# Another split of the index scores between the projections and the attention

**Trace summary.** One profiled execution on the slowest core, in us unless ns is written; L12 is line 12 of the kernel. 1 busy time (PEld: TensorE's weight loads), 2 busy tenths in 40 slices (PEclk: granted clock), 3 DMA queues, 4 the chain that ended last, 5 costly groups with the idle time before them and its releaser, 6 DMA issues.

```text
span 1728.4 us, 27094 instructions; the slowest of 8 cores (1709.2 to 1728.4 us)
## 1 busy us (share of the span) xinstructions
PE 1494.0 (86%) x9549; PEld 760.8 (44%) x9549; DVE 983.3 (57%) x1481; ACT 759.4 (44%) x1250; POOL 184.2 (11%) x186
## 2 busy tenths in 40 slices
PE   1389999999999999699999999958889999955787
PEld 1245555555555555364444445512224345522333
DVE  2153443544445432234579899788889954548734
ACT  2233333424333320104566766658876777610222
POOL 1000000000000000000000132200030210114430
PEclk9789999999999999799999999969999999967799
DMA  8962222132222113542224445150017203291282
GB/s 194 192 160 52 71 76 84 52 112 59 91 69 67 46 27 113 98 74 50 49 50 84 85 101 110 44 153 1 1 28 119 50 1 76 88 212 44 72 209 100
DMA packets 71365, 145.35 MB, mean 84 GB/s; under 512 B 29961, under 2 KB 47529, under 8 KB 62134
## 3 DMA queue, kind: packets, MB, share of 16 engines
q1 hardware_dynamic: 59474, 93.62, 18.0%
q0 software_dynamic: 11760, 50.01, 17.7%
HBM read 163.41 MB, written 30.20 MB: 112 GB/s over the span
## 4 chain that ended last, share of the span: by engine, by line
PE 45%; ACT 5%; DMA 3%; DVE 3%; issue 2%; POOL 0%; ACTq 0%; DVEq 0%; POOLq 0%; SPq 0%
PE ps L1160 17%; PE ps L1725 6%; PE ps L992 5%; PE ps L1313 3%; PE ps L1322 3%; PE ps L1323 3%; ACT ar L1014 3%; PE ps L1314 3%; PE ps L1005 2%; DMA big<-xk 2%; DMA big<-scr_a 1%; PE ps L1292 1%; PE ps L1171 1%; DVE sw L2039 1%; DVE ar L2019 0%
## 5 line engine op out<-in xcount | busy, mean ns | idle before, releaser
L1014 ACT ACTIVATE ar<-ps 128x1024 bf16<-128x1024 f32 x252 | 257.1, 1024 | 193.0 <-PE ps L992 190.8
L1160 PE MATMUL ps<-big 128*128 128x352 bf16 (+1 forms) x1920 | 315.5, 309 | 0.1
L497 PE MATMUL ps<-W_mv,hT 128*128 128x512 bf16 x1024 | 244.1, 394 | 0.0
L1160 PEld LDWEIGHTS ps<-big 128*128 128x128 bf16 x1920 | 170.1, 97 | 129.7 <-issue 57.8
L1361 ACT ACTIVATE ar<-ps 128x512 bf16<-128x512 f32 x288 | 171.6, 598 | 82.2 <-PE ps L1314 76.2
L1063 DVE TENSOR_SCALAR_CACHE_REDUCE ar<-ar,TH 128x4096 bf16<-128x4096 f32 (+2 forms) x54 | 203.4, 3766 | 4.6
L497 PEld LDWEIGHTS ps<-W_mv,hT 128*128 128x128 bf16 x1024 | 103.3, 101 | 116.9 <-issue 16.9
L992 PE MATMUL ps<-KIT,ar 64*128 64x512 bf16 x576 | 114.0, 392 | 23.8 <-ACT ar L1014 22.6
L1313 PE MATMUL ps<-QT,big 128*128 128x512 bf16 x288 | 111.3, 386 | 18.6 <-DMA big<-scr_a 13.9
L792 DVE SCALAR_TENSOR_TENSOR big<-big,ssq 128x2048 bf16<-128x2048 f32 (+1 forms) x33 | 77.4, 2345 | 76.6 <-ACT ssq L676 63.8
L1322 PE MATMUL ps<-ar,big 128*128 128x512 bf16 x288 | 110.1, 382 | 11.1 <-ACT ar L1368 11.0
(11 more groups left out here) (408 smaller groups left out, 1995.6 us busy)
## 6 DMA issues: line engine op xcount, KB each, us to landing
big<-xk SPq DMA_DIRECT2D x34, 1024.0 KB, 7.7
big<-w_own POOLq DMA_DIRECT2D x40, 512.0 KB, 5.3
big<-w_out POOLq DMA_DIRECT2D x3, 2048.0 KB, 38.7
W_mv<-w_mv POOLq DMA_DIRECT2D x2, 2048.0 KB, 22.5
scr_h<-hT SPq DMA_DIRECT2D x8, 512.0 KB, 5.3
big<-scr_h SPq DMA_DIRECT2D x4, 1024.0 KB, 11.5
ar<-scr_m SPq DMA_DIRECT2D x16, 256.0 KB, 4.3
scr_m<-ar SPq DMA_DIRECT2D x16, 256.0 KB, 2.9
```

The lines of the kernel that those rows point to most:

```text
L497: ins = e.matmul(out, lhsT=hT[:, c, hslot(s), :], rhs=wt[:, c, :], start=(c == 0), stop=(c == NCH - 1))
L1014: relu_a.then_inc(e.activation(Rb[:, R % 8, :, :], PS[:, b:b + 2, :], AF.Relu))
L1160: ins = e.matmul(bank_of(job)[:, 0:n], lhsT=Wu[:, u % NWU, c, :], rhs=hT2[:, c, t0:t0 + n], start=(c == 0), stop=(c == NCH - 1))
```

**Timings so far.**

| what | value |
|---|---|
| time, median of 3 | 1720.31 us (1719.16 to 1727.77) |
| the profiled execution | 1730.02 us |
| its span on the slowest core | 1728.4 us (all cores 1709.2 to 1728.4) |
| TensorE busy (PE) | 1494.0 us, 86% |
| VectorE busy (DVE) | 983.3 us, 57% |
| ScalarE busy (ACT) | 759.4 us, 44% |
| ReLU of ScalarE, L1014 | 257.1 us, 1024 ns each, x252 |
| own projection, L1160 | 315.5 us, x1920 |
| counting passes, L1063 and L1064 | 203.4 and 78.5 us |

**Reference program.**

```python
def indexer_scores(qi, ki, wi):
    s = jax.nn.relu(jnp.einsum('bqhd,bld->bqlh', qi.astype(jnp.float32), ki.astype(jnp.float32)))
    return jnp.einsum('bqlh,bqh->bql', s, wi.astype(jnp.float32)) * IDX_SCALE

def dsa_prompt(q, k, v, qi, ki, wi):
    ...
        scores = indexer_scores(qib, ki, wib)
        scores = jnp.where((key_pos[None, :] <= pos[:, None])[None], scores, -jnp.inf)
        _, idx = lax.top_k(scores, topk)
        valid = idx <= pos[None, :, None]
        return sparse_attend(qb, gather_rows(k, idx), gather_rows(v, idx), valid)
```

**Modification.** The first 72 steps R get 1 own matmul each instead of 5, steps 72 to 215 get 8, and the later ones 9 (before: 8 up to 143, then 10). 264 steps instead of 216 are done before the attention, the last 24 with every third attention step of part 0. VectorE takes three ReLUs of eight instead of four in the first 72 steps. Own units 30 to 39 go through slots 3 to 5 of the weight ring alone; the third search waits for own unit 29 and not for all of the own projection. The fourth search writes its throw-away output into a scratch and waits only before its mask. One cache-key buffer changes place, so two of the 8 gathers and one load of x (`load(1)`) are issued later, the latter just ahead of the load of the mLSTM states (CS).

```diff
                 def on_dve(R):
-                    return R < 72 and R % 2 == 1
+                    return R < 72 and R % 8 in (1, 3, 5)
...
+                NIDX = 264
 
                 def pair_bank(R):
-                    return 5 if R < 216 and R % 2 == 1 else 0
+                    return 5 if R < NIDX and R % 2 == 1 else 0
...
-                def select(e, w, p, extra):
+                def select(e, w, p, extra, scratch=None, mask_free=None):
...
-                    J = (mask_of(p)[:, 0:512 * ia], mask_of(p)[:, 512 * ia:4608])
+                    M = (mask_of(p)[:, 0:512 * ia], mask_of(p)[:, 512 * ia:4608])
+                    J = M if scratch is None else (scratch[:, 0:512 * ia], scratch[:, 512 * ia:4608])
...
+                    if mask_free is not None:
+                        w.wait_ge(*mask_free)
...
                     def own_until(R):
                         if R < 72:
-                            return 5 * (R + 1)
-                        if R < 144:
-                            return 360 + 8 * (R - 71)
-                        return min(NOWN_MM, 936 + 10 * (R - 143))
+                            return R + 1
+                        if R < 216:
+                            return 72 + 8 * (R - 71)
+                        return min(NOWN_MM, 1224 + 9 * (R - 215))
+
+                    def wu_slot(u):
+                        return u % NWU if u < 30 else 3 + u % 3
...
-                        for u in range(40 + NWU):
-                            w.wait_ge(pj_mm, NIW + 3 * (u - NWU + 1) if u >= NWU else 0)
-                            if 5 <= u < 40:
-                                wu_in[u % NWU].then_inc(e.dma_start(out=Wu[:, u % NWU, :, :], in_=w_own[u]), 16)
+                        for u in range(5, 40 + NWU):
                             if u - NWU >= 16:
                                 gate(u - NWU - 16)
+                            if u < 40:
+                                w.wait_ge(pj_mm, NIW + 3 * (WU_LAST[u] + 1) if WU_LAST[u] >= 0 else 0)
+                                wu_in[wu_slot(u)].then_inc(e.dma_start(out=Wu[:, wu_slot(u), :, :], in_=w_own[u]), 16)
...
-                        for R in range(216):
+                        for R in range(NIDX):
                             idx_pair(e, w, R)
...
-                                if q == 0:
-                                    R = 216 + n
+                                if q == 0 and n % 3 == 0:
+                                    R = NIDX + n // 3
                                     idx_pair(e, w, R)
-                                    if n >= 5 and n % 4 == 1:
+                                    if R % 4 == 1:
                                         idx_sums(e, w, (R - 5) // 4)
...
-                                for n in range(6):
+                                for n in range(5):
                                     index_keys(n)
                             if GRP[F] == 8:
                                 w.wait_ge(qk_mm, 144)
+                                index_keys(5)
+                                w.wait_ge(mk_w, 3)
                                 index_keys(6)
-                                w.wait_ge(mk_w, 3)
+                            if GRP[F] == 12:
+                                w.wait_ge(mk_w, 4)
                                 index_keys(7)
...
-                        w.wait_ge(pj_mm, NDV + 96)
+                        w.wait_ge(pj_mm, NIW + 3 * 30)
                         select(e, w, 2, True)
-                        w.wait_ge(qk_mm, 72)
-                        select(e, w, 3, False)
+                        select(e, w, 3, False, ar[:, 44032:48640], (qk_mm, 72))
...
-                    w.wait_ge(kT_mm, 24)
+                    w.wait_ge(kT_mm, 32)
                     load(1)
-                    w.wait_ge(kT_mm, 32)
                     w.wait_ge(qk_mm, 288)
                     cs_in.then_inc(e.dma_start(out=CS, in_=st_C.rearrange("s h (a p) d -> p (s h a) d", p=128)), 16)
```

More of the change, by code:

```diff
@@ L970, in on_dve @@
                 def on_dve(R):
-                    return R < 72 and R % 2 == 1
+                    return R < 72 and R % 8 in (1, 3, 5)
+                RELU_NTH = {}
+                for on in (True, False):
+                    for n, R in enumerate([R for R in range(288) if on_dve(R) == on]):
+                        RELU_NTH[R] = n + 1
+                NIDX = 264
                 def pair_bank(R):
-                    return 5 if R < 216 and R % 2 == 1 else 0
+                    return 5 if R < NIDX and R % 2 == 1 else 0
                 def relu_done(w, R):
[L977 to L980, removed]
+                    w.wait_ge(relu_d if on_dve(R) else relu_a, RELU_NTH[R])
                 def idx_pair(e, w, R):
@@ L987, in idx_pair @@
                         relu_done(w, R - 2)
-                    if R > 216:
+                    if R > NIDX:
                         relu_done(w, R - 1)
@@ L1070, in select @@
                     step(w, e.scalar_tensor_tensor(out=TH[:], in0=wk[:, NITER - 1, :], scalar=-0.5, in1=TH[:], op0=ALU.mult, op1=ALU.add))
-                    bs.then_inc(e.tensor_scalar(J[0], A[0], TH[:, 0:1], MASKED, op0=ALU.is_lt, op1=ALU.mult))
-                    mk_w.then_inc(e.tensor_scalar(J[1], A[1], TH[:, 1:2], MASKED, op0=ALU.is_lt, op1=ALU.mult))
+                    if mask_free is not None:
+                        w.wait_ge(*mask_free)
+                    bs.then_inc(e.tensor_scalar(M[0], A[0], TH[:, 0:1], MASKED, op0=ALU.is_lt, op1=ALU.mult))
+                    mk_w.then_inc(e.tensor_scalar(M[1], A[1], TH[:, 1:2], MASKED, op0=ALU.is_lt, op1=ALU.mult))
                 if True:
@@ L1094, in own_until @@
                         if R < 72:
-                            return 5 * (R + 1)
-                        if R < 144:
-                            return 360 + 8 * (R - 71)
-                        return min(NOWN_MM, 936 + 10 * (R - 143))
+                            return R + 1
[4 more added lines that the diff above has]
+                        return u % NWU if u < 30 else 3 + u % 3
+                    WU_LAST = {u: max([v for v in range(u) if wu_slot(v) == wu_slot(u)], default=-1) for u in range(40)}
+                    WU_NTH = {u: sum(1 for v in range(u + 1) if wu_slot(v) == wu_slot(u)) for u in range(40)}
                     def a_sync(e, w):
@@ L1157, in own_mm @@
                             if c == 0:
-                                w.wait_ge(wu_in[u % NWU], 16 * (u // NWU + 1))
+                                w.wait_ge(wu_in[wu_slot(u)], 16 * WU_NTH[u])
                                 free(job)
-                            ins = e.matmul(bank_of(job)[:, 0:n], lhsT=Wu[:, u % NWU, c, :], rhs=hT2[:, c, t0:t0 + n], start=(c == 0), stop=(c == NCH - 1))
+                            ins = e.matmul(bank_of(job)[:, 0:n], lhsT=Wu[:, wu_slot(u), c, :], rhs=hT2[:, c, t0:t0 + n], start=(c == 0), stop=(c == NCH - 1))
                             if c == NCH - 1:
@@ L1189, in a_tensor @@
                                 own_mm(8 + q // 48, q % 48 // 16, q % 16)
-                        idx_sums(e, w, 53)
                     def a_scalar(e, w):
@@ L1244, in a_vector @@
                         for m in range(9):
-                            for r in range(1, 8, 2):
+                            for r in (1, 3, 5):
                                 relu_dve(e, w, 8 * m + r)
@@ L1259, in build_program @@
                     ik_in = [sig("ik_in%d" % n, True) for n in range(8)]
-                    ikp = [KIT[:]] + [ar[:, o:o + 4096] for o in (0, 4096, 8192, 12288, 44032, 39424, 16384)]
+                    ikp = [KIT[:]] + [ar[:, o:o + 4096] for o in (0, 4096, 8192, 12288, 39424, 16384, 44032)]
                     qk_mm, eb_w, pv_mm, fin_a, fin_p = (sig(n) for n in ("qk_mm", "eb_w", "pv_mm", "fin_a", "fin_p"))
@@ L1282, in b_tensor @@
                         w.wait_ge(ev_a, 96)
-                        relu_done(w, 215)
+                        relu_done(w, NIDX - 1)
                         def turn_keys(n, q):
@@ L1389, in b_scalar @@
                             for n in range(72):
-                                if q == 0:
-                                    relu_act(e, w, 216 + n)
+                                if q == 0 and n % 3 == 0:
+                                    relu_act(e, w, NIDX + n // 3)
                                 if n + 2 < 72:
@@ L2126, in _ @@
                         w = Waits(e)
+                        b_sync(e, w)
                         a_sync(e, w)
-                        b_sync(e, w)
                         c_sync(e, w)
```

**Predicted.** TensorE was taken to set the pace up to the attention, ReLUs that of part 0's index steps. Stages summed to 495 us against 502; against those 7 us stood about 4 us behind the attention: 1718 us, range 1702 to 1733.

**Outcome.** The kernel now needs 1.9% more time.

The changed kernel takes 1758.18 us (median of 4 executions) against 1719.74 us before, a ratio of 1.019 with a 95% interval of 1.0141 to 1.024: slower by 1.9%. One of the 4 executions (1917.69 us) had one die at a clock of 0.83; this ratio and those of the experiments leave such executions out, and the other three took 1752.83, 1755.33 and 1761.04 us.

A forecast was written before the change was run, and what follows sets the result against it.

The forecast's parts named there:

- Shorter ring and late gates may cost some us of stalls: Own projection before the attention: the shorter weight ring and later gate multiplications may stall it by some us, not sized further.
- About 4 us for the load of x behind the attention: Behind the attention: a 1 MB load of x queues ahead of the awaited one, at 241 GB/s, costing about 4 us.
- That idle time is only exchanged: Attention part 0 and first 72 steps: TensorE idle time largely moves between them; stages sum to 495 us against 502.
- VectorE neither gives nor takes: Fourth search: VectorE starts earlier but needs part 0's last scores; last mask at 1406, part 3 at 1411; no effect.
- The strongest way to slower: First 72 steps: TensorE at 70% load loses its clock, the stage takes about 95 us and the kernel 1741 us.

**Why the prediction was wrong.**

The kernel was forecast about unchanged, at 1718 us and at most 1733 us; it took 1758 us, 1.9% more than before. The main cause is the order of work on GpSimd. The weights of the own projection went through half the ring, three slots instead of six, so those of unit u could only be loaded when unit u-3 was done. GpSimd issues these loads, and the gates stand in the same stream behind that wait; a gate is the multiplication of a finished unit that must be done and stored before its staging slot can be used again. So each gate came late, its store too, and ScalarE stood 36.6 us in 10 waits for the staging slot of the next unit. With that order alone mended, half ring kept, the stretch from the first index pair to the last own matmul went from 394.7 to 407.2 us over the cores down to 381.8 to 383.1 us, and the ratio from 1.019 to 1.008, some 19 us of the 33 us lost (1.1% and 1.9% of 1720 us).

The second cause is the 1 MB load of x moved to the end of the attention. Put back as well, with the scratch and the buffer order that belong to it, the ratio fell on to 0.9994, the other 15 us. Which cause is the larger is less sure than that there are two: with the load put back alone the ratio was 1.0142 with an interval of 1.0035 to 1.0249, and on the median core the gates were worth 16.6 us of their stretch and the load 14.8 us of its own.

- **"Shorter ring and late gates may cost some us of stalls" failed.** It was named but not sized and not put into the sum. From the first index pair to the last own matmul the forecast had 386 us; the median core took 399.7. Without the late gates it is 383.1. The loss is 12 to 24 us over the cores, 18 us on the core that was slowest. The size could have been estimated before: by the forecast's own pace a unit lasts some 10 us (48 matmuls at 8 in 1.73 us), and its first job is ready for ScalarE 3 to 4 us after the unit before it has ended. A gate (1.90 us) and a store (some 4 us), if they begin only at that end, come later than that.
- **About 4 us for the load of x behind the attention was too little.** That a load of x would stand ahead of the one that the chain waits for was right; its cost was taken as 1 MB at the rate of the read-back of K and V. The stretch behind the attention grew by 12.0 us on the median core, and on the core where it was longest from 221.7 to 237.8 us; putting the load back took 14.8 us off the median. A transfer ahead of others in a queue did not only add its own time here: the load of the mLSTM states (2 MB in rows of 0.5 KB), issued behind it, landed after 13.8 to 43.4 us, and with the states issued first after 9.7 to 15.2 us. That the 6 MB of output weights are what it met is argued from the times of issue (1522.48 us for the states, from 1528.38 us for the weights); no run took them away.
- **That idle time is only exchanged held; its gain was smaller.** The forecast moved index steps out of part 0 of the attention, where ReLUs made TensorE wait, into the first steps, where they would make it wait again. It gave 71 us to the first 72 steps (measured 69.5 in the changed kernel), 82 us to part 0 of the attention with 24 index steps (84 to 85), and 7 us of gain to the split. With both side costs mended the sum of the medians over the three stretches up to the end of the attention is 4.4 us less than before, and the measured ratio is 0.9994 with an interval of 0.9948 to 1.004, so neither 4 nor 7 us can be told from nothing in the time. On the slowest core before the change TensorE had waited 19.5 us for ReLUs in part 0; on the slowest core of the changed kernel it waited 11.1 us for them in the first 72 steps. Under the 82 us lies a misread border: part 1 of the attention began at 1283.2 us on the core that was read, not at 1287.0 us, so 72 attention steps without index steps take 66 to 71 us and not 62.0, and the 24 index steps cost less than the forecast gave them.
- **VectorE neither gives nor takes: held.** The last mask stood at 1424.1 us, part 3 began at 1437.1 us. The forecast's margin was misread: before the change part 3 began at 1422 us on the core that was read, not at 1411 us, so there was more room than said: 17.0 us on that core, 13.0 us on the others. With the fourth search's scratch or without it, the attention took the same 304 to 305 us on the median core.
- **The strongest way to slower, lost clock in the first stage, did not happen.** The granted clock was 0.95 over the 69.5 us of the first 72 steps; on the slowest core it was 0.66 in their first 10 us and 1.00 (full speed, 2.4 GHz) in the next 20 us, with TensorE busy 7.8 and 8.0 of each 10 us.

**What to carry to other kernels.**

When a ring gets shorter, look at what else stands in the stream of the engine that fills it. A wait for a slot delays all that is behind it in program order, and small work there (here a 1.90 us multiplication that frees a staging slot) belongs ahead of the wait. Before a load is moved to a point where others begin, list what is issued right behind it and what waits for each; and where the cores differ, look at a side cost on the worst core too, since the slowest core sets the time. A cost that the forecast names needs a size, even a rough one.

**What the runs showed of the hardware.**

- The landing time of one and the same 2 MB load in rows of 0.5 KB (the mLSTM states) ran from 9.7 to 46.2 us over kernels and cores. With no load of x right ahead of it, it took 9.7 to 23.5 us over the cores of four kernels; half a microsecond behind a 1 MB load 11.5 to 46.2 us in the two others. The Trainium skill, "DMA: Bandwidth & Descriptors", section "Queues, rings and completion order", says that each DMA engine takes turns between the queues packet by packet. The trace shows both queues in flight at once, the 1 MB load of x on the hardware queue for 52.1 us while the three 2 MB loads of weights on the software queue took 37.7 us each (median); the turns themselves no run here shows.
- The stage that waited for stores took a different time on each core (394.7 to 407.2 us), while the same stage bound by TensorE alone took 383.1 us within 1.3 us on every core. Here the spread between the cores was itself a sign that a transfer was on the path.
- With TensorE busy 57 of 69.5 us, the granted clock of the stage was 0.95; busy 7.3 of 26.7 us, it was 0.69. In the first of the two the low part lay at the start, behind a stretch in which TensorE had been busy 8.9 of 10 us: 0.66 over 10 us, then 1.00.
